# Odd attention of a two-layer denoising step: packed high and low parts in fp32r, scales on GpSimd

### What does this kernel compute?

```python
def odd_mixer(h, w_in, sink, w_out, ctx_k=None, ctx_v=None, rope=None):
    q, k, v = jnp.split(h @ w_in, [S_HEADS * S_HEAD_DIM, (S_HEADS + S_KV_HEADS) * S_HEAD_DIM], axis=-1)
    ...                                # 16 query heads of 64, 4 heads of keys and values
    if ctx_k is None:
        o = dense_attend(q, k, v, scale, sk)
    else:
        q = apply_rope(q, *rope)
        k = apply_rope(k, *rope)
        o = banded_attend(q, k, v, ctx_k, ctx_v, scale, sk)
    o = jnp.moveaxis(o, 3, 1).reshape(bsz, t_len, S_HEADS * S_HEAD_DIM)
    return o @ w_out, (k, v)

# inside the attention
    s_loc = jnp.where(allowed, einsum(q, k) * scale, NEG)
    s_ctx = einsum(q, ck) * scale
    p = jax.nn.softmax(jnp.concatenate([s_ctx, s_loc, s_sink], -1), axis=-1)
    o = einsum(p_ctx, cv) + einsum(p_loc, v)
```

### What does the change do?

Keys, queries, values and probabilities are kept as fp32r high and low parts. For the scores a key of 64 dimensions is packed with its own low part into 128 rows, and the query stands twice, so one full-array product gives the query's high part with both parts of the key, and a second the query's low part with both. The values stand as 64 high and 64 low columns; each pair of heads goes through them with the high and then the low part of the probabilities, and the two halves of the result are added (ScalarE copies one half across, VectorE adds). The low parts of the transposed probabilities are made by VectorE from PSUM once ScalarE has made the high ones, and the next head's transposes wait for that. Queries are rotated with tokens on the partitions, from PSUM, ahead of their transposes, which takes the permutation products away. The sink is put into PSUM as one more score column, so the exponential of the sink and its addition go away. The scaling of the probabilities moves from VectorE to GpSimd. The output projection reads new buffers, `mo_hi` and `mo_lo`.

```diff
+        with ExitStack() as part:
+            mo_hi, mo_lo = sb("mo_hi", [P, KT, Q], F32R, part), sb("mo_lo", [P, KT, Q], F32R, part)
+            qq_hi, qq_lo = sb("qq_hi", [P, S_HEADS, Q], F32R, part), sb("qq_lo", [P, S_HEADS, Q], F32R, part)
+            prob_o = sb("prob_o", [P, 2, SKEYS + 1], F32, part)
+            o_half, o_sum = sb("o_half", [P, 2, Q], F32, part), sb("o_sum", [P, 2, Q], F32, part)
...
+            k_raw, k_sw, k_past = osb("k_raw", [P, 2, W]), osb("k_sw", [P, 2, W]), osb("k_past", [P, KV_HEADS, PAST])
+            kk, rope_o, rope_q = osb("kk", [P, KV_HEADS, SKEYS], F32R), osb("rope_o", [P, 2, W]), osb("rope_q", [P, 2, 512])
+            v_w = osb("v_w", [P, 3, KV_HEADS * HEAD])
+            vv = osb("vv", [P, 5, KV_HEADS, 2 * HEAD], F32R)
+            pt_hi = osb("pt_hi", [P, 2, 5, 2, Q], F32R)
+            with ExitStack() as part:
+                q_sw, v_skip = sb("q_sw", [P, 2, 512], F32, part), sb("v_skip", [P, 512], F32, part)
+                q_two = sb("q_two", [P, 2, 8, 2, HEAD], F32, part)
+                v_p = sb("v_p", [P, 2, KV_HEADS * HEAD], F32, part)
+            pt_lo = osb("pt_lo", [P, 2, 5, 2, Q], F32R)
...
+            for h in range(S_HEADS):
+                two = h % 2
+                pool.wait_ge(s_over, h + 1)
+                nc.gpsimd.tensor_scalar(prob_o[:, two, 0:SKEYS], prob_o[:, two, 0:SKEYS], o_col[:, two, 3:4], None,
+                                        ALU.mult).then_inc(s_scaled, 1)
...
                     nc.scalar.copy(k_raw[:, j], ps[:, j, 0:W]).then_inc(s_proj, 1)
+                act.wait_ge(odd_loaded, 64)
+                nc.scalar.copy(kk[:, :, W:], k_past[:])
+                nc.scalar.copy(vv[:, 3:5, :, 0:HEAD], v_p[:].rearrange("p x (g d) -> p x g d", g=KV_HEADS)).then_inc(s_past, 1)
                 split_hi(act, c + 3)
                 act.wait_ge(w_used, c + 2)
                 for b in range(3):
-                    nc.scalar.copy(v_w[0:TB, b], ps[0:TB, 2 + b, 0:KV_HEADS * HEAD]).then_inc(s_v, 1)
+                    nc.scalar.copy(v_w[0:TB, b], ps[0:TB, 2 + b, 0:KV_HEADS * HEAD]).then_inc(s_vout, 1)
+                act.wait_ge(s_vout, 3)
+                nc.scalar.copy(vv[0:TB, 0:3, :, 0:HEAD], v_w[0:TB].rearrange("p x (g d) -> p x g d", g=KV_HEADS)).then_inc(s_v, 1)
                 split_hi(act, c + 4)
+
+                act.wait_ge(s_rope, 1)
+                for rows, e in ((own_rows(0), 0), (own_rows(0), 1), (own_rows(1), 1)):
+                    ins = nc.scalar.copy(kk[rows, e::2, 0:W], k_raw[own_rows(e)])
+                ins.then_inc(s_khigh, 1)
                 split_hi(act, c + 5)
-                act.wait_ge(w_used, c + 6)
                 for x in range(2):
-                    nc.scalar.copy(q_t[:, x], ps[:, x, :]).then_inc(s_proj, 1)
+                    act.wait_ge(s_qrope, x + 1)
+                    nc.scalar.copy(q_two[:, x, :, 1], q_two[:, x, :, 0]).then_inc(s_qtwo, 1)
                 for x in range(2):
-                    act.wait_ge(q_turned, x + 1)
-                    nc.scalar.copy(q_o[:, 4 * x:4 * x + 4], ps[:, 2 + x, :].rearrange("p (j q) -> p j q", j=4)).then_inc(s_proj, 1)
+                    for y in range(2):
+                        act.wait_ge(q_turned, 2 * x + y + 1)
+                        nc.scalar.copy(qq_hi[:, 8 * x + 4 * y:8 * x + 4 * y + 4],
+                                       ps[:, 2 + 2 * x + y, :].rearrange("p (j q) -> p j q", j=4)).then_inc(q_high, 1)
+
+            def sink_column(h):
+
+                nc.scalar.copy(ps[:, 2 * (h % 2) + 1, PAST:PAST + 1], sinks[:, 1, h:h + 1]).then_inc(s_sink, 1)
             def act_swa():
+                act.wait_ge(sinks_scaled, 1)
+                act.wait_ge(q_low, 4)
+                sink_column(0)
+                sink_column(1)
                 for h in range(S_HEADS + 1):
                     if h < S_HEADS:
                         two = h % 2
                         act.wait_ge(s_max, h + 1)
                         if h >= 2:
                             act.wait_ge(s_turned, h - 1)
-                        nc.scalar.activation(prob_o[:, two], flat(2 * two, 512 - W, 512 + PAST), ACT.Exp, scale=HEAD ** -0.5,
-                                             bias=o_col[:, two, 1:2], accum_out=o_col[:, two, 2:3])
-                        nc.scalar.activation(o_col[:, two, 3:4], sinks[:, 0, h:h + 1], ACT.Exp,
-                                             bias=o_col[:, two, 1:2]).then_inc(s_prob, 1)
+                        nc.scalar.activation(prob_o[:, two], flat(2 * two, 512 - W, 512 + PAST + 1), ACT.Exp, scale=HEAD ** -0.5,
+                                             bias=o_col[:, two, 1:2], accum_out=o_col[:, two, 2:3]).then_inc(s_prob, 1)
+                        if h + 2 < S_HEADS:
+                            act.wait_ge(s_prob, h + 1)
+                            sink_column(h + 2)
                     if h in OUT_SPLIT:
                         split_hi(act, *OUT_SPLIT[h])
                     if h:
-                        g, j = divmod(h - 1, GROUP)
+                        p, e = divmod(h - 1, 2)
                         act.wait_ge(s_turned, h)
-                        if j == 0 and g >= 2:
-                            act.wait_ge(s_out, g - 1)
-                        nc.scalar.copy(pt_w[0:TB, g % 2, :, j], ps[0:TB, 4, 0:3 * Q].rearrange("p (k q) -> p k q", k=3))
-                        nc.scalar.copy(pt_p[:, g % 2, :, j], ps[:, 5, 0:2 * Q].rearrange("p (k q) -> p k q", k=2)).then_inc(s_pt, 1)
-                        if j == GROUP - 1 and g:
-                            out_high(g - 1)
-                out_high(KV_HEADS - 1)
-
-            def out_high(g):
-                act.wait_ge(s_out, g + 1)
-                nc.scalar.copy(mix_hi[:, 2 * g:2 * g + 2, 0:Q],
-                               ps[:, 6 + g % 2, 0:2 * Q].rearrange("p (j q) -> p j q", j=2)).then_inc(s_hi, 1)
+                        if e == 0 and p >= 2:
+                            act.wait_ge(s_out, p - 1)
+                        nc.scalar.copy(pt_hi[0:TB, p % 2, 0:3, e], ps[0:TB, 4, 0:3 * Q].rearrange("p (k q) -> p k q", k=3))
+                        nc.scalar.copy(pt_hi[:, p % 2, 3:5, e], ps[:, 5, 0:2 * Q].rearrange("p (k q) -> p k q", k=2)).then_inc(s_pt, 1)
+                        if e == 1 and p:
+                            out_half(p - 1)
+                        elif p >= 2:
+                            out_high(p - 2)
+                out_high(S_HEADS // 2 - 2)
+                out_half(S_HEADS // 2 - 1)
+                out_high(S_HEADS // 2 - 1)
+
+            def out_half(p):
+
+                act.wait_ge(s_out, p + 1)
+                for e in range(2):
+                    ins = nc.scalar.copy(o_half[own_rows(e), p % 2], ps[own_rows(1 - e), 6 + p % 2, e * Q:(e + 1) * Q])
+                ins.then_inc(s_half, 1)
+
+            def out_high(p):
+                act.wait_ge(s_sum, p + 1)
+                nc.scalar.copy(mo_hi[:, p], o_sum[:, p % 2]).then_inc(s_hi, 1)
...
             def dve_odd_in(i, s):
                 c = C0[i]
-                for b in range(2, 6):
-                    split_lo(dve, c + b)
-
-                nc.vector.tensor_scalar(sinks[:, 1], sinks[:, 0], -1.0, None, ALU.mult).then_inc(sinks_turned, 1)
+                split_lo(dve, c + 2)
+
+                nc.vector.tensor_scalar(sinks[:, 1], sinks[:, 0], HEAD ** 0.5, None, ALU.mult).then_inc(sinks_scaled, 1)
+
+                dve.wait_ge(s_past, 1)
+                nc.vector.tensor_tensor(kk[own_rows(1), :, W:], k_past[own_rows(1)], kk[own_rows(1), :, W:].bitcast(F32), ALU.subtract)
+                nc.vector.tensor_tensor(vv[:, 3:5, :, HEAD:], v_p[:].rearrange("p x (g d) -> p x g d", g=KV_HEADS),
+                                        vv[:, 3:5, :, 0:HEAD].bitcast(F32), ALU.subtract)
+                split_lo(dve, c + 3)
+                dve.wait_ge(s_v, 1)
+                nc.vector.tensor_tensor(vv[0:TB, 0:3, :, HEAD:], v_w[0:TB].rearrange("p x (g d) -> p x g d", g=KV_HEADS),
+                                        vv[0:TB, 0:3, :, 0:HEAD].bitcast(F32), ALU.subtract).then_inc(s_vlow, 1)
                 dve.wait_ge(s_swap, 1)
-                dve.wait_ge(odd_loaded, 48)
                 cos, sin = (rope_o[:, j].unsqueeze(1).broadcast_to((P, 2, W)) for j in range(2))
                 nc.vector.tensor_tensor(k_sw[:], ps[:, 5:7, 0:W], sin, ALU.mult)
                 link(dve, dve_chain, nc.vector.tensor_tensor(k_raw[:], k_raw[:], cos, ALU.mult))
                 nc.vector.tensor_tensor(k_raw[:], k_raw[:], k_sw[:], ALU.add).then_inc(s_rope, 1)
-
-                dve.wait_ge(s_rope, 1)
-                for e in range(2):
-                    for to in (e, 1 - e):
-                        ins = nc.vector.tensor_copy(k_two[own_rows(to), e::2, 0:W], k_raw[own_rows(e)])
-                ins.then_inc(s_keys, 1)
-                cos, sin = (rope_o[:, j, 0:Q].unsqueeze(1).broadcast_to((P, 4, Q)) for j in range(2))
+                split_lo(dve, c + 4)
+
```

(166 more changed lines are left out.)

### What does the profiler show before the change?

One profiled execution on the slowest core, in us unless ns is written; L12 is line 12 of the kernel. 1 busy time (PEld: TensorE's weight loads), 2 busy tenths in 40 slices (PEclk: granted clock), 3 DMA queues, 4 the chain that ended last, 5 costly groups with the idle time before them and its releaser, 6 DMA issues.

```text
span 1492.4 us, 18608 instructions; the slowest of 8 cores (1447.2 to 1492.4 us)
## 1 busy us (share of the span) xinstructions
PE 1423.4 (95%) x7662; PEld 1161.2 (78%) x7662; DVE 846.0 (57%) x1351; ACT 603.8 (40%) x1025; POOL 3.6 (0%) x8
## 2 busy tenths in 40 slices
PE   2799999999989999999999999999999999999997
PEld 1688888878858664457879999979999997545896
DVE  3776566565574344445566565565444436634886
ACT  2332222232244344433463334354343445435775
POOL 0000000000000000000000000000000000000000
PEclk9999999999999988887999999999999999859999
DMA  8776866776682200000337765764554464352792
GB/s 251 244 251 210 270 222 211 246 238 230 222 280 96 99 31 1 1 8 0 108 114 252 244 228 185 212 189 129 153 158 126 145 176 126 102 182 77 239 346 114
DMA packets 52029, 250.61 MB, mean 168 GB/s; under 512 B 6185, under 2 KB 8937, under 8 KB 36073
## 3 DMA queue, kind: packets, MB, share of 16 engines
q1 hardware_dynamic: 51945, 249.43, 51.6%
HBM read 248.28 MB, written 1.13 MB: 167 GB/s over the span
## 4 chain that ended last, share of the span: by engine, by line
PE 89%; ACT 3%; DVE 3%; DMA 2%; issue 1%; SPq 1%; DVEq 0%; ACTq 0%
PE ps L1239 55%; PE ps L1252 5%; PE ps L1307 4%; PE ps L1277 3%; PE ps L1266 3%; PE ps L1547 2%; PE ps L1673 2%; PE ps L1618 2%; PE ps L1524 1%; PE ps L1353 1%; ACT w_hi L299 1%; DMA ada_ring<-in_ada_w 1%; DMA first_cols<-in_ada_w 1%; PE ps L1534 1%; PE ps L1698 1%; PE ps L1599 1%
## 5 line engine op out<-in xcount | busy, mean ns | idle before, releaser
L307 DVE TENSOR_TENSOR w_lo<-w_raw,w_hi 128x1024 fp32r<-128x1024 f32 (+2 forms) x296 | 317.4, 1113 | 408.3 <-ACT w_hi L299 408.2
L299 ACT CAST w_hi<-w_raw 128x1024 fp32r<-128x1024 f32 (+2 forms) x296 | 270.2, 960 | 605.4 <-PE ps L1239 514.5
L1239 PE MATMUL ps<-hx_hi,w_hi 128*128 128x312 f32 (+1 forms) x1016 | 339.7, 334 | 1.1 <-DVE w_lo L307 1.1
L1239 PE MATMUL ps<-hx_lo,w_hi 128*128 128x312 f32 (+1 forms) x1016 | 339.6, 334 | 0.0
L1239 PE MATMUL ps<-hx_hi,w_lo 128*128 128x312 f32 (+1 forms) x1016 | 339.6, 334 | 0.0
L1239 PEld LDWEIGHTS ps<-hx_hi,w_hi 128*128 128x128 f32 x1016 | 191.2, 188 | 16.4 <-DVE w_lo L307 1.6
L1239 PEld LDWEIGHTS ps<-hx_lo,w_hi 128*128 128x128 f32 x1016 | 191.2, 188 | 14.9
L1239 PEld LDWEIGHTS ps<-hx_hi,w_lo 128*128 128x128 f32 x1016 | 191.2, 188 | 14.9
L1239 PE MATMUL ps<-hh_hi,w_hi 128*128 128x312 f32 (+1 forms) x528 | 177.9, 337 | 3.0 <-DVE hh_lo L923 3.0
L801 DVE SCALAR_TENSOR_TENSOR ada_ring<-ada_ring,cond 128x1024 f32<-128x1024 f32 x136 | 161.1, 1218 | 32.3 <-DMA ada_ring<-in_ada_w 32.3
L1239 PE MATMUL ps<-hh_lo,w_hi 128*128 128x312 f32 (+1 forms) x528 | 177.6, 336 | 0.0
(11 more groups left out here) (291 smaller groups left out, 1874.8 us busy)
## 6 DMA issues: line engine op xcount, KB each, us to landing
ada_ring<-in_ada_w SPq DMA_DIRECT2D x136, 512.0 KB, 6.9
w_raw<-in_ffn_gu SPq DMA_DIRECT2D x66, 1024.0 KB, 6.7
w_raw<-in_ffn_dn SPq DMA_DIRECT2D x48, 704.0 KB, 5.1
more_raw<-in_last_gu SPq DMA_DIRECT2D x15, 1024.0 KB, 8.7
w_raw<-in_even_in SPq DMA_DIRECT2D x8, 1024.0 KB, 6.4
w_raw<-in_last_gu SPq DMA_DIRECT2D x7, 1024.0 KB, 7.2
w_raw<-in_odd_in SPq DMA_DIRECT2D x6, 1024.0 KB, 5.8
more_raw<-in_last_dn SPq DMA_DIRECT2D x6, 1024.0 KB, 9.7
```

The source lines that it names most:

```text
L299: nc.scalar.copy(w_hi[:, c % SPLIT, part], raw(c)[:, part]).then_inc(hi_done, 1)
L307: nc.vector.tensor_tensor(w_lo[:, c % SPLIT, part], raw(c)[:, part], w_hi[:, c % SPLIT, part], ALU.subtract).then_inc(lo_done, 1)
L1239: ins = nc.tensor.matmul(out, w, a[:, k0 + t, 0:n], start=first and t == 0 and w is wh and a is hi, stop=last and t == tiles - 1 and w is wl)
```

### How long did it take before?

| | before |
|---|---|
| three runs | 1468.68, 1470.32, 1486.76 us |
| span of the profiled execution, slowest core (2) | 1492.4 us |
| spans of the other cores in it | 1447.2 to 1474.9 us |
| mean granted TensorE clock, core 2 and the others | 0.957, and 0.969 to 0.989 |
| busy over the span: PE, DVE, ACT, POOL | 95%, 57%, 40%, 0% |
| core 2, 1300 to 1348 us (in the attention): PE busy, DVE, ACT, clock | 48.00, 17.92, 16.41 us, 0.56 |
| core 2, between 1276 and 1368 us: ScalarE's copies waited for the transposes | 40.4 us, 15 times |
| the same stretch: VectorE's maximum waited for the scores | 28.8 us, 11 times |
| first to last exponential of the attention, core 0 | 1265.1 to 1317.4 us |
| the same, core 2 | 1284.3 to 1353.4 us |
| the same, core 3 | 1284.0 to 1334.7 us |

### What was predicted before the run?

A closed loop over VectorE, GpSimd, TensorE and ScalarE was to bound attention: 20 us more, plus 5 ahead, minus 4 behind, plus 2 for splits, +23 (+36 at half clock). Taken as +20, it predicted 1490 us, between 1474 and 1508.

### What happened to the run time?

New time over old: 1.0338, so slower.

The changed kernel is slower: 1526.13 us (median of four runs) against 1477.59, a ratio of 1.0338 with a 95% interval of 1.0224 to 1.0451. Some executions of either kernel ran slower because the cores of one die were at a lower clock, such as that of 1629.83 us among the four; the ratios leave them out, the medians do not. Most of the growth sits in one place.

| core | 0 | 1 | 2 | 3 | 4 | 5 | 6 | 7 | median |
|---|---|---|---|---|---|---|---|---|---|
| before, us | 52.3 | 58.3 | 69.1 | 50.7 | 52.2 | 50.8 | 56.9 | 52.2 | 52.2 |
| changed, us | 93.8 | 92.8 | 93.2 | 92.9 | 93.4 | 93.7 | 92.6 | 92.2 | 93.1 |

The account below looks back on a forecast made before the run.

Parts of the forecast that it names:

- The direction: Whole kernel: slower, +20 us taken; within 2% of before 0.73, slower by over 2% 0.25, faster by over 2% 0.02.
- the loop itself: Attention: the next maximum waits until the low parts are subtracted; 4.6 us a head, about 75 us for sixteen heads.
- TensorE stops setting the pace: Attention: fp32r and full-array products cut TensorE's part from 3.5 to 2.3 us a head, leaving it half idle.
- GpSimd's term: Attention loop: GpSimd's scaling of probabilities, estimated at 0.9 us from 884 ns for 768 columns.
- The other terms of the plain turn: Attention loop: maximum and scalar step 0.95 us, inversion 0.25, transposes 0.8, two copies 0.75, subtractions 0.9, plus hand-overs.
- the splits of output weights: Attention: output splits at four heads add 2 us.
- The turn that was added up: Attention loop: maximum, inversion, GpSimd's scaling, transposes, ScalarE's rounding, subtraction of low parts; 4.6 us with hand-overs.
- the discount taken for it: Whole kernel: a slowest core already at half clock in attention loses less, so +20 us instead of +23 to +36.
- Half clock: Attention loop: should TensorE's clock fall to half, transposes take 0.75 us more and a head 5.4.
- the sum with it: Whole kernel: all terms together at half clock, up to +36 us, against +23 at full clock.
- Ahead and behind: Around the attention loop: extra roundings and subtractions cost about 5 us ahead; 4 come back behind.

Follow-up runs that it names:

- both alterations: The changed kernel with the scaling back on VectorE and VectorE's order altered; first to last exponential 49.2 us instead of 93.1, four executions 1475.65 to 1618.63 us.

### Why was the prediction wrong?

The direction and the loop itself were right, its size and the weight given to the clock were not: 20 us more than before, 1490 us and at most 1508 were forecast; 1526.13 was measured, 48.5 more than before.

- **The main cause.** The changed attention is a closed loop over VectorE, GpSimd, TensorE and ScalarE. VectorE's program puts the subtraction of the low parts, which waits for the transposes of a head, ahead of the maximum and the reciprocal that the next head's scaling and transposes need. So 1.09 us of maximum and reciprocal, 1.76 of scaling, 1.34 of transposes, 0.86 of rounding and 0.80 of subtraction run one after another, and in most turns work on the output besides: 6.5 us a turn on average. With the scaling back on VectorE and VectorE's order altered, all other work kept, the attention took 49.2 us from the first to the last exponential instead of 93.1, and 52.2 before.
- **TensorE stops setting the pace: right.** It was busy for 50.65 of 52.20 us over the attention on core 7 before, and for 47.72 of 92.20 after. The forecast put its work at 2.3 us a head with fp32r products; with the loop opened (scaling on VectorE, order altered) it was busy for 31.67 us at a clock of 0.97, 2.1 us a head. So the saving was real, but in the changed kernel it lies off the path.
- **GpSimd's term, 0.9 us: wrong by 0.8.** It was scaled from a bare copy of 768 columns on 32 partitions (884 ns). The scaling of 568 columns on 128 partitions took 1703 ns, where VectorE took 516. Over 14 turns the miss is 11 us. The other terms of the plain turn were about right: 4.6 us were forecast, 5.24 measured at full clock, and at half clock 5.4 and 5.79. The Trainium skill, GPSIMD Engine Reference, section "4.1 Engine selection", says to use VectorE for elementwise work and calls one-input operations on GpSimd roughly line-rate; the first half agrees with this trace, the second does not: 3.3 times VectorE's time was measured, and the measurement decides.
- **Terms left out.** The output work inside the loop was put at nothing but 2 us for the splits of output weights. ScalarE's copy of half of the output and VectorE's sum stand between the rounding and the subtraction at every second head: 1.25 us in each of six turns, 7.5 us in all. The turn that was added up does not list them, though the sum waits for a copy that ScalarE makes only after the rounding. In five of the other turns VectorE waits in the same way for the rounded output rows, and in three of them a split of 1.22 us follows: 5.4 us in all.
- **The clock, and the discount taken for it.** Half clock was named as a possibility with 5.4 us a head, and the sum with it was 36 us more than before; that was then cut to 20, because one core's attention had run at half clock before. This step failed. The half clock came on all eight cores (0.60 to 0.65 over the stretch, on core 7 0.65 against 0.93 before), and the cut gave away 16 of the 28.5 us by which 48.5 exceeds the forecast of 20. That one core's attention grew by 24 us (69.1 to 93.2), but before the change seven of the eight took 51 to 58 us, and they grew by 34 to 43; so its 69 us were no measure of what there was to lose. At half clock the forecast loop would have taken 86 us for sixteen heads, against 93.1 measured. The clock itself was a small part of the growth: idle products brought it to 0.94 and more, and the attention fell from 93.1 only to 88.4 us.
- **Ahead and behind.** Forecast were 5 us more ahead of the attention loop and 4 less behind it. On core 0 it was 4.1 more ahead and 3.3 more behind: the last head still goes through the scaling, the rounding and the low parts one after another, and an idle burst of six products on TensorE takes 2.78 us at half clock where it took 1.47 before.
- **GpSimd or the loop?** With the kernel before altered only in that GpSimd scales, the same 1702 ns cost 4.5 us over the stretch; in the changed kernel taking it off gave 17.7 us, and 16.3 on a core whose clock stayed the same. The duration costs in full only inside the closed loop. The larger share is the order: the maximum and the work on the output moved within VectorE's program, and nothing else, gave 28.5 us. On core 0, where it gave 30.1, 24.8 of them are operations that left the loop and 5.0 the clock that rose with it.
- **What stays open.** Why the clock fell and rose as it did. Waits alone do not tell: with the loop opened TensorE was busy for 65% of the stretch and had 0.97, and one core of the kernel before was busy for 98% and had 0.68. And whether the kernel with both alterations is faster as a whole than the kernel before.

### What carries over to other kernels?

When an engine's program gets a new operation that waits for the far end of a pipeline, look at what stands behind it in the same program: if that starts the next item, the pipeline has become a loop, and every duration in it counts in full, however idle the engines are. Write down one turn with its waits and add up all of it, small copies too, and put the operations that start the next item ahead of the wait. An offload to a slower engine is judged by whether its time lies in that loop, and priced from the same form and partition count, not from a bare copy.

### What did the runs show of the hardware?

- GpSimd's multiplication by a per-partition scalar, 128 x 568 fp32, took 1702 to 1707 ns in the four runs that had it there, also where VectorE was at work beside it; VectorE's took 515 to 519. A copy of 32 x 768 on GpSimd took 884.
- TensorE's granted clock over the attention was 0.93 on core 7 before, with TensorE busy for 97% of the time, and 0.65 after the change, with 52%; with idle products added it was 0.96 on core 0 with 67%. The busy share alone does not fix it: 0.68 was seen with 98% busy (core 2 before) and 0.97 with 65% (core 2 with both alterations).
- The rise from 0.60 to 0.96 and its like on the other cores was worth 4.7 us of 93 in this loop, which other engines bound. A turn without output work took 5.24 us at full clock and 5.79 at half.
